# Streaming the weights of an encoder layer: paired chunks laid out partition by partition

## The edit

The array `weight_pairs` of 123 pairs x 128 partitions x (4096 + 64) float32 has its two outer axes exchanged: the 123 rows of one partition lie one behind the other, 123 x 16,640 bytes = 2,046,720 bytes, and then come those of the next partition. The transfer that loads a pair takes one row of 16 KB from each partition's stretch. Its size, its destination, its semaphore and its waits are as before, and the padding is kept.

```diff
             def load_pair(c):
                 slot = slot_of("w", c)
                 slot_free(LOADS.index(("w", c + 1)))
-                sp.dma_start(raw[:, slot:slot + 2].rearrange("p s n -> p (s n)"), weight_pairs[c // 2][:, 0:2 * SUBS * N]).then_inc(
+                sp.dma_start(raw[:, slot:slot + 2].rearrange("p s n -> p (s n)"), weight_pairs[:, c // 2, 0:2 * SUBS * N]).then_inc(
                     raw_landed[slot // 2], 16)
...
-        "weight_pairs": np.pad(weights[:PAIRED].reshape(-1, 2, P, SUBS * N).transpose(0, 2, 1, 3).reshape(-1, P, 2 * SUBS * N),
+        "weight_pairs": np.pad(weights[:PAIRED].reshape(-1, 2, P, SUBS * N).transpose(2, 0, 1, 3).reshape(P, -1, 2 * SUBS * N),
                                ((0, 0), (0, 0), (0, PAD))),
```

## What the kernel has to compute

```python
def encoder_layer(h, p_l, ...):
    xn = rmsnorm(h, g_pre_mix)
    proj = xn @ w_in                                   # 2048 x 8704
    qa, ka, va, qb, kb, vb, gate_a, gate_b = jnp.split(proj, offs, axis=-1)
    ...
    ya = neighbourhood_attention(qa, ka, va, rpb) @ w_branch_a
    yb = gqa_attention(qb, kb, vb) @ w_branch_b
    mix = (jax.nn.sigmoid(gate_a) * ya + jax.nn.sigmoid(gate_b) * yb) @ w_out
    h = h + rmsnorm(mix, g_post_mix)
    gu = rmsnorm(h, g_pre_ffn) @ w_ffn_in              # 2048 x 11264
    g, u = jnp.split(gu, 2, axis=-1)
    h = h + rmsnorm((jax.nn.silu(g) * u) @ w_ffn_out, g_post_ffn)
    e = p_l @ w_ple
    h = h + rmsnorm(jax.nn.sigmoid(h @ w_ple_gate) * e, g_ple)
    return h
```

## Baseline

| | |
|---|---|
| time, median of 3 runs | 812.63 us (806.17 to 815.94) |
| the profiled execution, its own time | 808.78 us |
| its span, on the slowest core | 807.0 us (801.5 to 807.0 over the 8 cores) |
| TensorE matmuls busy | 595.2 us, 74% |
| VectorE, ScalarE, GpSimd busy | 115.3, 91.5, 26.0 us |
| HBM read | 265.17 MB, 329 GB/s over the span |
| chain of work that ended last | DMA 71%, PE 20%, issue 7% |

### One profiled run, no edit

One profiled execution on the slowest core, in us unless ns is written; L12 is line 12 of the kernel. 1 busy time (PEld: TensorE's weight loads), 2 busy tenths in 40 slices (PEclk: granted clock), 3 DMA queues, 4 the chain that ended last, 5 costly groups with the idle time before them and its releaser, 6 DMA issues.

```text
span 807.0 us, 5503 instructions; the slowest of 8 cores (801.5 to 807.0 us)
## 1 busy us (share of the span) xinstructions
PE 595.2 (74%) x2366; PEld 201.3 (25%) x2366; DVE 115.3 (14%) x180; ACT 91.5 (11%) x175; POOL 26.0 (3%) x27
## 2 busy tenths in 40 slices
PE   0998999996775769678666777677667686666775
PEld 0433444431121212222111222222112122211223
DVE  3045100300002211310100101101010000000314
ACT  3001101121021101210100001100010000000312
POOL 5321000000000000000000000000000000000000
PEclk9999999999999877898999988999899999998988
DMA  8999999999999999999999999999999999999991
GB/s 259 308 335 337 341 336 338 341 336 339 338 334 341 340 344 338 342 335 344 339 343 343 346 333 339 342 342 341 338 343 340 342 342 344 339 344 339 340 328 55
DMA packets 19888, 266.05 MB, mean 330 GB/s; under 512 B 2380, under 2 KB 2892, under 8 KB 3480
## 3 DMA queue, kind: packets, MB, share of 16 engines
q1 hardware_dynamic: 19784, 265.44, 97.2%
q10 hardware_dynamic: 80, 0.26, 0.1%
HBM read 265.17 MB, written 0.52 MB: 329 GB/s over the span
## 4 chain that ended last, share of the span: by engine, by line
DMA 71%; PE 20%; issue 7%; ACT 0%; DVE 0%; SPq 0%; DVEq 0%; POOLq 0%; POOL 0%
DMA raw<-weight_pairs 71%; PE bank L904 12%; PE bank L899 7%; PE bank L937 0%; PE bank L982 0%; DVE out_t L858 0%; DVEq L181 0%; ACT shift L471 0%; ACT ka_t L506 0%; SPq L385 0%; PE bank L927 0%; DVE ffn L615 0%; POOLq L181 0%; POOL n_rstd L453 0%; SPq L404 0%
## 5 line engine op out<-in xcount | busy, mean ns | idle before, releaser
L904 PE MATMUL bank<-raw,h_s 128*64 128x512 f32 (+1 forms) x928 | 216.7, 618 | 89.4 <-DMA raw<-weight_pairs 89.4
L904 PEld LDWEIGHTS bank<-raw,h_s 128*64 128x64 f32 x928 | 66.5, 151 | 231.3 <-DMA raw<-weight_pairs 123.8
L904 PE MATMUL bank<-raw,hid_s 128*64 128x512 f32 x352 | 90.6, 664 | 39.0 <-DMA raw<-weight_pairs 39.0
L904 PE MATMUL bank<-raw,own_s 128*64 128x512 f32 x384 | 91.2, 626 | 20.6 <-DMA raw<-weight_pairs 20.6
L471 ACT COPY shift<-bank 64x512 f32<-64x512 f32 (+1 forms) x61 | 34.1, 560 | 541.8 <-PE bank L904 541.1
L899 PE MATMUL bank<-raw,win_s 128*128 128x512 f32 x160 | 76.3, 619 | 22.4 <-DMA raw<-weight_pairs 22.4
L904 PEld LDWEIGHTS bank<-raw,hid_s 128*64 128x64 f32 x352 | 25.8, 151 | 102.8 <-DMA raw<-weight_pairs 55.9
L904 PEld LDWEIGHTS bank<-raw,own_s 128*64 128x64 f32 x384 | 27.2, 142 | 82.0 <-issue 51.8
L899 PEld LDWEIGHTS bank<-raw,win_s 128*128 128x128 f32 x160 | 30.8, 197 | 60.5 <-issue 55.7
L904 PE MATMUL bank<-raw,att_s 128*64 128x512 f32 x128 | 32.3, 644 | 13.5 <-DMA raw<-weight_pairs 13.5
L904 PE MATMUL bank<-raw,mix_s 128*64 128x512 f32 x128 | 34.2, 690 | 8.1 <-DMA raw<-weight_pairs 7.5
(11 more groups left out here) (144 smaller groups left out, 235.6 us busy)
## 6 DMA issues: line engine op xcount, KB each, us to landing
raw<-weight_pairs SPq DMA_DIRECT2D x123, 2048.0 KB, 32.8
raw<-weight_singles SPq DMA_DIRECT2D x3, 1024.0 KB, 32.3
raw<-x_win SPq DMA_DIRECT2D x1, 1024.0 KB, 7.8
raw<-x_rest SPq DMA_DIRECT2D x1, 1024.0 KB, 10.4
raw<-weight_singles SPq DMA_DIRECT2D x2, 512.0 KB, 31.1
rope_kt<-rope_k SPq DMA_DIRECT2D x1, 256.0 KB
bias<-rpb_rows SPq DMA_DIRECT2D x1, 256.0 KB
y<-out_t SPq DMA_DIRECT2D x1, 256.0 KB, 2.9
```

The source lines that it names most:

```text
L904: ins = nc.tensor.matmul(bank[half, acc_bank(a), 0:width], stationary[NAMES[u]][:, k], moving, start=k < 2, stop=ends)
```

## Timing with the edit

The kernel now needs 0.52% less time.

The changed kernel took 805.22 us (median of 20 runs, 802.71 to 812.0); the kernel before, run beside it, 808.82 us (median of 20 runs). The ratio is 0.9948 with a 95% interval of 0.9928 to 0.9967: about 0.5% or 3.6 us faster, clear of its uncertainty. The 812.63 us shown above was the median of the first three runs, 3.8 us above that of twenty.

The account below looks back on a forecast made before the run. The prediction took the kernel as bound by its transfers: 123 paired loads of 6.17 us, 759 us of the 807 us span, plus 48 us untouched. It forecast 815 us, a figure no term sums to, with 803 to 838 us 8 times in 10.

Parts of the forecast that it names:

- its likeliest case: Whole kernel: time within 1% of before, chance 0.51, because bytes, packets, buffer and waits do not change.
- the cap on a gain of 13 us: Load queue: the best slice shows 346 GB/s against about 340, so at most 1.7% or 13 us can be gained.
- a gain is capped low; a loss has more room: Paired loads: gain at most 13 us, loss can be larger; faster by over 1% 0.17, slower by over 1% 0.32.
- The terms that were called untouched: Outside the paired loads: start, activations, constants, single chunks and tail, 48 us in all, claimed not to be touched.
- the 48 us outside the paired loads: The rest of the 807 us span beside 759 us of paired loads, claimed to stay the same.
- The rival of the prediction: Paired loads: runs 2 MB apart reopen memory more often, 330 GB/s, pairs 782 us, kernel 836 us; slower by over 1% 0.32.
- both steps are odd multiples of 256 bytes: Starts of a transfer's 128 runs, 16,640 bytes apart before, 2,046,720 after: memory expected to serve them at nearly the same rate.

## Looking back

### Why the prediction was right in its frame and wrong in its direction

The prediction said that the kernel is bound by its transfers, that bytes, packets, buffers and waits stay the same, and that the rate would stay nearly the same, so that the time would be within 1% (its likeliest case). That held: 808.82 us became 805.22 us (ratio 0.9948, interval 0.9928 to 0.9967), with the same 19784 packets, 97.6% of the engines' span taken by the load queue in place of 97.2%, and 339 GB/s in place of 340 between 200 and 400 us. The range of 803 to 838 us held the time, and the cap on a gain of 13 us was not reached.

Three things were wrong.

- The direction. The prediction gave 815 us, 2.4 us above the 812.63 us it started from, and held a loss of over 1% about twice as likely as such a gain (0.32 and 0.17), on the step "a gain is capped low; a loss has more room". No term of its sum gives these 2.4 us: the step reasoned from how far the time could go, and took it for where it would go. Measured beside each other, the changed kernel was 3.6 us faster. The rows far apart were not served worse: the 16 KB packets took 770 ns on average in place of 772, and the slowest 1% fell from over 1,548 ns to over 1,394 ns.
- The terms that were called untouched. Of the 48 us outside the paired loads, the prediction counted the tail as unchanged. But the 16 DMA engines do not finish together, and how far apart they finish changed with the layout: in the last 20 us of the weight stream they stood idle for 4.1 us on average before and 2.5 us after. Of the 2.3 us by which the profiled spans fell, 1.6 us lie between the start of the 117th of the 123 pairs and the last weight packet; the stream ahead of it gave 1.0 us, no more than two executions of one kernel differ by, and 0.3 us were lost behind it.
- The starting point. 812.63 us was a median of three runs with a spread of 10 us; that of twenty was 808.82 us. This alone is 3.8 us, as much as the effect, and it lay in the direction of the miss.

The rival of the prediction, rows that "reopen memory more often" and pull the rate down to 330 GB/s and the time to 836 us, was priced by the 309 GB/s at 20 to 40 us. That stretch shows 308 GB/s after the change and so says nothing about the layout. The time depends on the rows' places far more than that price where it does bite: with the same packets, but the 128 rows of a transfer at starts that agree in the low 21 bits (no padding, each partition's rows in a stretch of exactly 2 MiB), the kernel took 1,662.0 us at 161 GB/s. The change escapes that: with 256 bytes of padding for each row the starts lie 2,046,720 bytes apart from partition to partition, 50,432 short of 2 MiB. The prediction's remark that both steps are odd multiples of 256 bytes fits this, but it rested on no row: none of the kernel before shows what equal starts cost, and of the even multiples only 2 MiB itself was run.

The main cause of the measured outcome: the time barely moves because the same bytes pass at the same rate (339 GB/s in place of 340) as long as the rows of a transfer do not all start at the same low address bits; with starts exactly 2 MiB apart and no padding the time doubles (1,662.0 us). The 3.6 us are gained by the layout, where several pairs of one partition lie side by side in place of the 128 rows of a single pair. Beside before on one chip, 3, 41 and 123 pairs side by side gave ratios of 0.9952, 0.9959 and 0.9955, so the partition-by-partition order of all 123 is not needed. In all three the neighbouring partitions also start further apart (49,920 bytes or more, 16,640 before), and no run separates the two. That it is the low bits of the step between partitions was tried and fell on that chip: with those of before (2 MiB + 16,640 bytes) the ratio beside it was 0.9964. In the traces all these layouts have in common that slow packets are rarer and that the engines end more nearly together, which accounts for 1.1 to 1.9 us; that this is how the time is gained is argued from them, not shown, since one of two runs with the step of 2 MiB + 16,640 bytes had both and no gain (1.0001, on another chip). Whether the chip or scatter made that difference stays open, as the changed kernel did not run on that other chip.

### What to carry to other kernels

When a full queue of large transfers sets the time, as here, reordering the rows in memory moved it by half a per cent, and the thing to guard is that the rows of one transfer do not start at equal low address bits: print the stride from partition to partition, and keep it off 2 MiB, the one power of two that was run here and that doubled the time. Count the end of a stream as a term of its own, from the last few transfers' DMA share, since engines that end apart leave the others idle. And put an effect of half a per cent beside its control on the same chip before a theory is built on it: one layout measured 1.000 and 0.996 on two chips, and the theory that the low bits of the stride bring the gain rested on that difference until the control was run.

### What the runs showed of the hardware that was not expected

Rows at starts 2 MiB apart to the byte halve the rate of all eight cores together (161 GB/s on the slowest core in place of 330; the median 16 KB packet 1,648 ns in place of 645). The occupancy does not show it: the queue is 98.5% occupied, and the DMA share stays near 1.00. The rate and the time from a pair's issue to its landing do (72.2 us in place of 32.8). A full queue thus does not show that the memory gives what it can.

With good starts, over a third of the 16 KB packets take only 608 to 611 ns (42% of them before, 36% after). If all did, 16 engines would move about 429 GB/s, an estimate (16 x 16,384 bytes / 611 ns); the mean of 770 to 772 ns gives the 340 GB/s of the stream. The Trainium skill, HBM Reference, section Specifications (TRN2), states about 425 GB/s for a core that streams alone and a share of about 358 GB/s where both cores of a stack do. With all eight cores streaming, the traces here stay below the latter at 340 GB/s, and no run here had a core stream alone.
